# Another order in the recurrent blocks of a mixer layer, and all three products of a recurrent input on VectorE

## The diff under test

Three things are written differently, all ahead of the output projection.

- The product is made in another order, by VectorE alone. `gated_x` multiplies (1 + gate) by the tokens, and is called as soon as the gates are out; `inputs` multiplies by (1 + decay), then by the root. GpSimd's `input_factor` is gone.
- The small steps on start states (`starts`, `add_from`) move from GpSimd into VectorE's `scans`. GpSimd modulates up to three blocks ahead.
- Orders: `row_columns` comes after the window inputs, into another PSUM bank and from a buffer of its own (`later_rows`); `row_part(1, 1)` and the second `rows_copy` come one tile earlier; SyncE issues the last two window tiles ahead of its wait for the gate rows. Gates wait for the taps of their own group only. The two context units go together on ScalarE (gates, then tanh and exp of both, then both roots), and their gates stand between the halves of slot 0 on TensorE.

The core of the diff:

```diff
@@ SyncE
-                elif i == 13:
+                elif i == 15:
                     s.wait_ge(row_quad, ADA_COLS // QUAD)
@@ TensorE
-                if g == 1:
+                if g == 0:
                     row_part(1, 1)
-            row_columns()
             for g in range(GT):
                 pe.wait_ge(w_lo, AT[(W_RX, g)] + 1)
...
                     .then_inc(rx_mm, 1)
+            row_columns()
@@ TensorE, gates(u)
-                pe.wait_ge(tap, 12 * (q + 1))
...
                 for n in range(8):
+                    pe.wait_ge(tap, 12 * q + TAPPED[n % 4 if q == WINDOW else n // 2])
@@ TensorE
-            recurrent_inputs(SLOT0, all_groups)
-            for u in UNITS_OF[CONTEXT]:
-                gates(u)
+            recurrent_inputs(SLOT0, early)
+            gates(2)
+            recurrent_inputs(SLOT0, late)
+            gates(3)
@@ ScalarE, gates_out(u)
                 elif u >= 4:
-                    a.wait_ge(from_step, FROM_READ[u - 2])
-                    if u >= 6:
-                        a.wait_ge(unit_done, u - 5)
+                    a.wait_ge(unit_done, u - 3)
@@ VectorE
+            def gated_x(u):
+                v.wait_ge(gate_out, 8 * (u + 1))
+                v.wait_ge(tap, 12 * (UNIT_BLOCK[u] + 1))
+                v.scalar_tensor_tensor(out=un_i[u], in0=un_i[u], scalar=1.0, in1=xr[UNIT_BLOCK[u]], op0=ALU.add,
+                                       op1=ALU.mult).then_inc(input_done, 1)
             def inputs(u):
-                for i, part in enumerate((un_a[u], un_i[u])):
-                    v.wait_ge(*((input_done, u + 1) if i == 0 else (factor, 2 * u + 1)))
-                    v.scalar_tensor_tensor(out=un_u[u], in0=part, scalar=1.0, in1=un_u[u], op0=ALU.add, op1=ALU.mult)\
-                     .then_inc(factor, 1)
+                v.wait_ge(input_done, u + 1)
+                v.wait_ge(decayed, 8 * (u + 1))
+                v.scalar_tensor_tensor(out=un_i[u], in0=un_a[u], scalar=1.0, in1=un_i[u], op0=ALU.add, op1=ALU.mult)\
+                 .then_inc(factor, 1)
+                v.wait_ge(factor, 2 * u + 1)
+                v.wait_ge(rooted, u + 1)
+                v.tensor_tensor(un_u[u], un_u[u], un_i[u], ALU.mult).then_inc(factor, 1)
@@ VectorE, in the loop over q
                 if q > SLOT0 + 1:
                     inputs(u)
                     scans(u)
+                    gated_x(UNITS_OF[q - 1][0])
@@ GpSimd
-            def input_factor(u):
-                g.wait_ge(rooted, u + 1)
-                g.wait_ge(tap, 12 * (UNIT_BLOCK[u] + 1))
-                g.tensor_tensor(un_u[u], un_u[u], xr[UNIT_BLOCK[u]], ALU.mult).then_inc(input_done, 1)
```

More of the change, by code:

```diff
@@ L382, in hybrid_layer @@
         PREP_END = 28
-        FROM_READ = {2: 1, 3: 2} | {u: 2 * u - 5 for u in range(4, NU - 1)}
         TAPPED = [6 * (g // 2) + 5 + g % 2 for g in range(GT)]
@@ L892, in _ @@
                 root(u)
-            first_tap(SLOT0)
+            first_tap(SLOT0, [0, 1])
             a.wait_ge(conv_tap, SIDES_USED)
             gates_out(2)
-            decay_tanh(2)
-            decay_exp(2)
-            root(2)
+            first_tap(SLOT0, [2, 3])
             gates_out(3)
-            a.wait_ge(w_lo, AT[(W_OUT, 0)])
-            first_tap(SLOT0 + 1, [0, 1])
-            decay_tanh(3)
-            decay_exp(3)
-            gates_out(4)
-            first_tap(SLOT0 + 1, [2, 3])
-            root(3)
-            decay_tanh(4)
-            decay_exp(4)
-            root(4)
-            for q in range(SLOT0 + 2, NB):
+            for u in UNITS_OF[CONTEXT]:
+                decay_tanh(u)
+                decay_exp(u)
+            for u in UNITS_OF[CONTEXT]:
+                root(u)
+            a.wait_ge(w_lo, AT[(W_OUT, 0)])
+            for q in range(SLOT0 + 1, NB):
                 u = UNITS_OF[q - 1][0]
@@ L1172, in scans @@
                                          op0=ALU.mult, op1=ALU.add).then_inc(scan, 1)
+                v.wait_ge(scan, GT * (u - 1))
+                end = un_i[u][:, :, 0 if u == 3 else width[UNIT_BLOCK[u]] - 1]
                 if u < 4:
+                    d = u - 2
+                    step(v.tensor_tensor((start_base, start_part)[d][:], end.unsqueeze(1).broadcast_to([P, NS, GT]),
+                                         start[:, :, d:d + 1].broadcast_to([P, NS, GT]), ALU.mult))
+                    v.tensor_scalar(from_at[:, d, :], end, (from_f, from_b)[d][:, 0:1], None, ALU.mult)\
+                     .then_inc(unit_done, 1)
+                    if u == 3:
+                        step(v.tensor_tensor(start_base[:], start_base[:], start_part[:], ALU.add))
@@ L1174, in scans @@
                     return
-                v.wait_ge(scan, GT * (u - 1))
+                s_ = u - 3
                 if u < NU - 1:
-                    v.scalar_tensor_tensor(out=start_at[:], in0=end_of(u), scalar=start[:, u - 3, 2:3],
-                                           in1=start_base[:, u - 3, :], op0=ALU.mult, op1=ALU.add).then_inc(unit_done, 1)
-                else:
-                    v.wait_ge(from_step, FROM_READ[u - 1] + 1)
-                    for d, part in ((0, from_f[:, NS:NS + 1]), (1, from_b[:, 1:2])):
-                        step(v.scalar_tensor_tensor(out=from_at[:, d, :], in0=end_of(u), scalar=part,
-                                                    in1=from_at[:, d, :], op0=ALU.mult, op1=ALU.add))
+                    step(v.scalar_tensor_tensor(out=start_at[:], in0=end, scalar=start[:, s_, 2:3],
+                                                in1=start_base[:, s_, :], op0=ALU.mult, op1=ALU.add))
@@ new lines, in scans @@
+                v.wait_ge(unit_done, u - 2)
+                v.scalar_tensor_tensor(out=from_at[:, 0, :], in0=end, scalar=from_f[:, s_:s_ + 1], in1=from_at[:, 0, :],
+                                       op0=ALU.mult, op1=ALU.add).then_inc(unit_done, 1)
+                if u == NU - 1:
+                    step(v.scalar_tensor_tensor(out=from_at[:, 1, :], in0=end, scalar=from_b[:, 1:2],
+                                                in1=from_at[:, 1, :], op0=ALU.mult, op1=ALU.add))
+                    v.wait_ge(unit_done, u - 1)
@@ L1201, in _ @@
             conv_input(3)
[L1202 removed]
+            conv_taps(42, 92)
+            taps_of(WINDOW, 0)
+            conv_taps(92, 98)
+            taps_of(WINDOW, 1)
             row_columns()
[L1204 to L1208 removed]
+            x_parts(CONTEXT)
             edge_gates(0)
[L1210 to L1211 removed]
+            conv_taps(98, GT * (MAIN_K + 1))
             edge_gates(1)
[L1213 removed]
             x_parts(SLOT0)
+            for u in UNITS_OF[WINDOW]:
+                gated_x(u)
             taps_of(CONTEXT, 0)
[L1216 removed]
             taps_of(CONTEXT, 1)
             x_parts(SLOT0 + 1)
+            inputs(0)
+            taps_of(SLOT0, 0)
             inputs(1)
[L1220 removed]
             taps_of(SLOT0, 1)
@@ L1227, in _ @@
                 if q == SLOT0 + 1:
+                    for c in UNITS_OF[CONTEXT]:
+                        gated_x(c)
+                    taps_of(q, 0)
                     inputs(2)
                     scans(2)
-                    taps_of(q, 0)
                     edge_gates(4)
```

82 lines of the change are left out of this document (18 added, 64 removed).

## The program it belongs to

```
h    = x * (1 + scale) + shift                  # scale, shift from c; context tokens with their own
cv, cg, rx, rg = split(h @ w_in)                # 512 columns each
y_cv = silu(layer_norm(dwconv31(cv * sigmoid(cg))))
xr   = dwconv4(rx)                              # 4 taps along the tokens
for d in (forward, backward):                   # gated linear recurrence
    r, i  = sigmoid(xr @ wa[d]), sigmoid(xr @ wx[d])
    log_a = -8 * r * softplus(-lam[d]);  a = exp(log_a)
    u     = sqrt(1 - a * a) * (i * xr)
    h_t   = a_t * h_(t-1) + u_t                 # starts from the final state over the context
x = layer_norm(alpha * x + g1 * (concat(y_cv, (h_f + h_b) * gelu(rg)) @ w_out))
x = layer_norm(alpha * x + g2 * conv_ffn(x * (1 + scale2) + shift2))
```

## The kernel as it stood

| what | value |
| --- | --- |
| median of 3 runs | 692.65 us (691.75 to 692.67) |
| the profiled execution, its own time | 694.48 us |
| its span on the slowest core (core 4) | 692.6 us, the others 680.1 to 691.6 us |
| granted clock, mean of core 4 | 0.905 |
| busy: TensorE, VectorE, GpSimd, ScalarE | 590.1, 521.5, 371.3, 315.2 us |
| the chain that ended last, by engine | VectorE 37%, TensorE 31%, issue 12%, DMA 8%, GpSimd 6%, ScalarE 4% |

### One profiled run, no edit

The page is one execution under the profiler, slowest core; times in us unless marked ns, Lnnn a source line. Parts: engine busy times, 40 slices in busy tenths (PEclk is TensorE's granted clock), DMA queues, the critical chain, the costliest instruction groups (busy, mean ns, idle before and its releaser), DMA issues.

```text
span 692.6 us, 8454 instructions; the slowest of 8 cores (680.1 to 692.6 us)
## 1 busy us (share of the span) xinstructions
PE 590.1 (85%) x3110; PEld 508.4 (73%) x3110; DVE 521.5 (75%) x879; ACT 315.2 (46%) x522; POOL 371.3 (54%) x230
## 2 busy tenths in 40 slices
PE   4679987979489859888993989999999999999960
PEld 2258876957379849787572749999988989898850
DVE  1535984478485749974789777888888888888877
ACT  2234363029448777649831354333333334343330
POOL 0036685800686427975463266666666666656543
PEclk7559998789879979998997999999999999999996
DMA  8997874003024024141572255243434334344401
GB/s 243 328 300 238 250 237 184 0 1 122 2 93 150 4 93 154 61 147 61 159 274 74 98 175 183 93 151 122 152 121 147 128 131 140 124 136 138 149 35 61
DMA packets 23481, 94.52 MB, mean 136 GB/s; under 512 B 2704, under 2 KB 2832, under 8 KB 21136
## 3 DMA queue, kind: packets, MB, share of 16 engines
q1 hardware_dynamic: 22432, 90.31, 38.6%
q10 hardware_dynamic: 1008, 3.67, 1.6%
HBM read 92.92 MB, written 1.05 MB: 136 GB/s over the span
## 4 chain that ended last, share of the span: by engine, by line
DVE 37%; PE 31%; issue 12%; DMA 8%; POOL 6%; ACT 4%; SPq 1%; DVEq 0%; ACTq 0%; POOLq 0%
DVE work L1408 21%; PE ps L519 17%; DVE work L1390 6%; DMA work<-x_win 5%; PE ps L687 3%; POOL work L1470 3%; PE ps L635 3%; PE ps L650 3%; DMA work<-w_mix 2%; POOL work L1483 2%; DVE work L1129 2%; DVE work L1151 2%; ACT work L988 2%; PE ps L560 1%; PE ps L568 1%
## 5 line engine op out<-in xcount | busy, mean ns | idle before, releaser
L1450 POOL TENSOR_TENSOR ring<-work,ring 128x1024 fp32r<-128x1024 f32 x82 | 203.6, 2494 | 184.4 <-ACT ring L762 184.4
L519 PE MATMUL ps<-x,ring 128*128 128x384 f32 (+1 forms) x1344 | 248.0, 343 | 0.2 <-POOL ring L1450 0.2
L519 PEld LDWEIGHTS ps<-x,ring 128*128 128x128 f32 x1344 | 239.7, 191 | 9.7 <-POOL ring L1450 4.8
L1408 DVE SCALAR_TENSOR_TENSOR work<-ps,work 128x252 f32<-128x252 f32 (+1 forms) x352 | 167.1, 480 | 31.8 <-ACT work L988 21.6
L519 PE MATMUL ps<-x,keep 128*128 128x260 f32 (+2 forms) x864 | 116.3, 296 | 12.7 <-DVE work L1129 11.6
L519 PEld LDWEIGHTS ps<-x,keep 128*128 128x128 f32 x864 | 113.6, 194 | 14.4 <-DVE work L1129 11.8
L762 ACT ACTIVATE ring<-work 128x1024 fp32r<-128x1024 f32 x82 | 84.0, 1049 | 16.3 <-DMA work<-w_mix 16.3
L730 PE MATMUL ps<-ring,x 128*128 128x512 f32 x264 | 65.5, 397 | 8.7 <-POOL ring L1450 7.9
L1129 DVE SCALAR_TENSOR_TENSOR work<-ps,pars,work 128x256 f32<-128x256 f32 (+2 forms) x108 | 45.1, 481 | 31.9 <-ACT work L795 31.8
L730 PEld LDWEIGHTS ps<-ring,x 128*128 128x128 f32 x264 | 48.1, 188 | 23.4 <-issue 13.2
L635 PE MATMUL ps<-work 128*128 128x256 f32 (+2 forms) x176 | 53.2, 467 | 13.9 <-DVE work L1129 8.9
(11 more groups left out here) (148 smaller groups left out, 585.2 us busy)
## 6 DMA issues: line engine op xcount, KB each, us to landing
work<-w_up SPq DMA_DIRECT2D x44, 512.0 KB, 4.4
work<-w_ada SPq DMA_DIRECT2D x32, 512.0 KB, 6.9
work<-w_mix SPq DMA_DIRECT2D x24, 512.0 KB, 7.5
work<-w_down SPq DMA_DIRECT2D x22, 512.0 KB, 3.9
work<-x_slot SPq DMA_DIRECT2D x8, 1040.0 KB, 5.4
work<-w_ada SPq DMA_DIRECT2D x8, 1024.0 KB, 19.4
work<-gate ACTq DMA_DIRECT2D x7, 512.0 KB, 3.6
work<-rows SPq DMA_DIRECT2D x2, 1024.0 KB, 5.4
```

The costliest lines, as they stand in the source:

```text
L519: mm = pe.matmul(dst, w[:, a, k * P:(k + 1) * P], x[:, b, k, lo:lo + n], start=k == 0 and i == 0, stop=k == KT - 1 and i == 2)
L1408: v.scalar_tensor_tensor(out=part, in0=z_of(p, s)[:, dr:dr + OWN // GRID_W, at:at + w], scalar=tap_w[:, p, s, k:k + 1], in1=part, op0=ALU. ...
L1450: g.tensor_tensor(hi[:, 1], land[LAND_OF[i]], hi[:, 0].bitcast(F32), ALU.subtract).then_inc(w_lo, 1)
```

## On the chip

The kernel now needs 3.8% less time.

The changed kernel takes 666.76 us (median of 4 executions, 663.5 to 668.17) where the kernel before takes 692.66 us in the same set: a ratio of 0.962, 95% interval 0.9583 to 0.9657. The forecast was 667.6 us. The profiled execution took 663.5 us; its span is 661.6 us, on core 0, against 692.6 us before, so the trace shows 31.0 us of gain, the medians 26 to 30. Medians of the experiments, like ratios, leave out executions in which cores of one die ran longer at a lower granted clock.

A forecast was written before the change was run, and what follows sets the result against it. The bound: a ring of engines in the recurrent part, up to the window scans' end, on which the second output-projection half and feed-forward start hang. Ending those scans 25.0 us earlier gives 692.65 - 25.0 = 667.6 us; forecast 660 to 676, range 654 to 683.

The forecast's parts named there:

- Mark 1: End of the window inputs on TensorE, 144.90 us before; forecast 133.9, a gain of 11.0.
- Mark 1 to 2: From the window inputs' end to the window gates leaving ScalarE (162.56 us before, forecast 150): forecast 16.1 us long.
- Mark 2 to 3: From the window gates to the split of slot 1 (197.49 us before, forecast 169.1): forecast 19.1 us long.
- Mark 3 to 4: From slot 1's split to slot 3's split (241.64 us before, forecast 226.2): two new queues, forecast 57.1 us long.
- Mark 4 to 5: Three loops, slot 3's split to the last slot's split: 52 us with nothing in the way plus 8 of collisions, 60.
- Mark 5 to 6: Tail from the last slot's split to the window scans' end: 55 us plus 8.5 of collisions, forecast 63.8.
- A: Rival: GpSimd's subtractions fall beside taps, so the collision charges come back: about 650 us; chance 0.13 (A and better).
- B: Rival: the ring keeps its old pace, gates waiting for scans two units back in each later loop: 683 us; chance 0.22.
- C: Rival: GpSimd blocks VectorE's 27 slot and context products, 707 us; slower from 2.2 us a product; chance 0.06.
- D: Rival: no change, the start of the feed-forward half hangs on something not seen; chance 0.04.
- mark 6: End of the window scans on VectorE, 374.96 us before; forecast 350, a gain of 25.

The follow-up runs named there:

- front_only: The kernel before with only the new orders around the window inputs; products, small steps and context units as before: 682.5 us, ratio 0.9824.
- rest_only: The changed kernel with the orders around the window inputs undone, one-column matmuls ahead of the window inputs again: 676.0 us, ratio 0.9732.
- taps_first: The changed kernel with ScalarE's first taps of slot 1 moved earlier, two behind the first context unit's exp, two behind slot 0's gates: 654.7 us, ratio 0.9425.
- lows_moved: The changed kernel with the output projection's eight weight subtractions moved in time, two to VectorE, and GpSimd's convolution scaling made later; computes everything: 648.8 us, ratio 0.933.
- light_lows: The changed kernel with GpSimd's subtraction for the output projection's eight weight tiles cut to 8 of 1024 columns: 650.5 us, ratio 0.9375.
- third_on_gpsimd: The changed kernel with the last product (with the root) of the nine context and slot units made by GpSimd: 677.1 us, ratio 0.9751.

## Looking back

### Why the prediction was right, and where its steps missed

The forecast of 667.6 us lies 0.8 us above one median and 3.4 above the other, inside its own range of 660 to 676. Against the profiled execution's span it is 6.0 us too long, the sum of misses of both signs; that it meets the first median within 0.8 us is partly luck.

*Mark 1, 2.8 us too late.* The start was right (114.2, measured 113.77), and the weight tiles charged at nothing cost nothing. The term that failed is the duration: 19.66 us was carried over from a row whose first part had run at the lower clock, though the earlier trace rows shows 0.50 right ahead of it. With the clock at 1.00 throughout, the same matmuls take 17.29. front_only shows it by itself, and rest_only, with the old order, has 19.00.

*Mark 1 to 2, 1.8 us too short.* The step that failed is the clock: the one-column matmuls were taken at the upper level because dense matmuls stand ahead of them, and the gates 2 us shorter. On core 0 the clock falls among the former: they take 4.82 us for 3.5, inside the bounds, and the gates with their tanh 13.3 for 12. On core 6, where the clock stays up, they take 3.63 and 11.2, and the stage is 14.5 us, shorter than the 16.1 forecast. What decides which core keeps its clock stays open.

*Mark 2 to 3, 0.3 us too short.* Right: TensorE's 11.57 us gap is gone. That the order brings this is read from the rows; no run takes it away by itself.

*Mark 3 to 4, 4.0 us too long.* Both waits are there, with 6.13 and 3.09 us for 7 and 3.1, and taps_first shows that waits for slot 1's taps set this stage. Mis-sized were three terms. The 1.5 us for GpSimd's modulation didn't come: the split at 219.15 takes 2.33 us, its bare price. ScalarE's chain ahead of slot 1 was laid out 1.5 us too long: VectorE starts on those taps 24.1 us behind mark 3, as soon as the first of the two is out, where 25.6 were laid out. And from ScalarE's last tap of slot 1 (209.20) to mark 4 it is 12.3 us where 13.1 were taken. The table loads in that chain cost what the rows said.

*Mark 4 to 5, 0.6 us too short.* VectorE is nearly full there, as forecast (60.1 of 60.6 us). The 52 us with nothing in the way were nearly right: lows_moved has 52.8, 1.2 of it the cast's collision. The 8 us of collisions came to 7.8 against lows_moved. Right in size, wrong in place, so the size is partly luck: they were expected on splits and products, and fell on the scans, 2.1 us at 230.27 and 6.0 at 265.89.

*Mark 5 to 6, 2.0 us too long.* light_lows measures the collisions at 61.8 - 54.3 = 7.5 us (8.5 taken); 54.3 is the tail without them (55 taken). It still has 6.5 us of waits for ScalarE's taps of the last slot; with half of these gone, lows_moved has 51.6. The collisions fell on the convolution's split (6.01 for 1.83) and on two steps of four elements (4.50 for 0.44), not on the last products.

*The rivals.* A, no collisions, didn't come; lows_moved, which takes most of them away, has 648.8 us, near the 650 that A gave. B asked for a wait of the gates on the scans in every loop; the 3.1 us stand at slot 0 alone. C, VectorE blocked: the products of 1024 elements take 1.92 us at most, where it decides from 2.2 for each of them. (With the 16.5 us of collisions that the sum already holds, slower would start at (25 + 16.5) / 27 + 1.24 = 2.8.) third_on_gpsimd shows that moving one of the three away makes it slower. D fell with front_only, whose 12.3 us at mark 6 reach the end whole. The move of the small steps, and TensorE's new place for the context gates, were not tried by themselves.

### What to carry to other kernels

Cut the span at hand-overs and sum stage by stage; then check each stage's length in the next trace, where it can be read to half a microsecond even when the total can't. A duration is only worth carrying over with the clock it ran at: work moved out of a trough of small matmuls gets cheaper by itself, and what stands behind them can still run at the lower clock, as the gates do on core 0 until 140 us. Where VectorE is the bound, look for what GpSimd does beside its two-input instructions, and move that to a time when VectorE waits or reads PSUM, rather than to another engine.

### What was not expected of the hardware

The length of a VectorE instruction doesn't shield it. A step on four elements a partition takes 0.22 us alone and 2.18 and 2.32 us beside GpSimd's subtractions at 323.49, about the length of one such subtraction each. The Trainium skill (SBUF — State Buffer, Who interferes with whom) says that the one who issues first holds the shared ports for the whole instruction and the other is blocked; these rows, and the scans above with 6.05 us more beside 6.58 us of GpSimd work, agree.

It goes the other way as well: a modulation of eight instructions takes 4.34 us where VectorE waits and then makes taps, and 10.20 beside its scans, products and a split. No engine waits for a modulation in this trace.

```profile
189.22 4.34 POOL L1483 TENSOR_SCALAR work<-work,mod 128x260 f32<-128x260 f32 x8 [5.17 <-DMA work<-x_slot]
...
232.51 10.20 POOL L1483 TENSOR_SCALAR work<-work,mod 128x260 f32<-128x260 f32 x8
```
